# Feed-forward's last output chunks in two token parts, with each norm's mean of squares summed onto all partitions

### Which function is being tuned?

```python
def rms_norm(x, g):
    xf = x.astype(jnp.float32)
    y = xf * lax.rsqrt(jnp.mean(xf * xf, -1, keepdims=True) + EPS)
    return y.astype(x.dtype) * g

def conv_ffn(h, prev, w_in, conv_w, conv_b, w_out):
    up = h @ w_in                                   # 1024 -> 2 x 2816
    full = jnp.concatenate([prev, up], axis=1)
    ...                                             # causal convolution of width 3
    a, b = jnp.split(c, 2, axis=-1)
    y = (jax.nn.gelu(a) * b) @ w_out                # 2816 -> 1024
    return y, full[:, n:]

for l in range(2):
    hp = rms_norm(xp, norm_mix_pre[l])              # layer 0: retention, layer 1: sparse attention
    ...
    xp = xp + rms_norm(mp, norm_mix_post[l])
    fp, cp = conv_ffn(rms_norm(xp, norm_ffn_pre[l]), ...)
    xp = xp + rms_norm(fp, norm_ffn_post[l])
    ...                                             # the same for the sample tokens xs
```

### What does the change do?

The last four output chunks of each feed-forward's second half (`m` from 4 to 7) are computed in two token parts of 288 and 256 columns: all four for part 0, then all four for part 1. The squares of `y` are kept in a tile `squares`, and a part's mean of squares is taken by eight f32 products with a 128x128 matrix of 1/1024 (`sum_part`), so that root and reciprocal run on all 128 partitions and no spreading follows. Behind layer 0 `expanded_norms` is replaced by two plain norms for each part, placed among the remaining products, and the first two input units take tokens of part 0 first. Behind layer 1 the transposes and copies of part 0 stand among the last products. The residual adds of these two norms go from GpSimd and VectorE to VectorE alone. The weights of chunks 6 and 7 get tiles of their own.

```diff
+WHOLE = 4
+PARTS = ((0, 288, 72), (288, 256, 64))
...
-                units.append(("ffn_out", layer, (half, m), 1))
+                units.append(("ffn_out", layer, (half, m), 2 if half and m >= WHOLE else 1))
...
+            def sum_part(i, p):                                             # TensorE
+                pe.wait_ge(part_squared, RH + i + 1)
+                for m in range(DC):
+                    ins = pe.matmul(part_sums(p), mean_all[:, :], squares[:, m, part_of(p)], start=(m == 0), stop=(m == DC - 1))
+                order(ins, part_summed)
...
+            def first_tokens():
+                u = O_IN
+                unit(u)
+                for k in range(DC):
+                    if k == 4:
+                        sample_products(u, xsO)
+                        u = O_IN + 1
+                        unit(u)
+                    pe.wait_ge(h_ready, DC * 3 + k + 1)
+                    for t in range(1, 3):
+                        ins = token_products(u, k, t)
...
+                    if k in (1, 6):
+                        sum_part(2 if k == 1 else 3, 1)
+                sample_products(u, xsO)
...
+                for k in range(DC):
+                    u = O_IN + k // 4
+                    pe.wait_ge(h_ready, DC * 4 + k + 1)
+                    for t in range(3, NT):
+                        ins = token_products(u, k, t)
...
+                for m in range(2, WHOLE):                                   # TensorE, second half of ffn
+                    unit(u1 + m)
+                    feature_chunk(u1 + m, 0, FH, aH, aL)
                 pe.wait_ge(tail_ev, 4 * FH + 1 if layer else 2 * FH + 1)
+                for m in range(WHOLE, DC):
+                    late_product(layer, m, 0)
+                late_product(layer, 4, 1, 0, 4)
+                sum_part(4 * layer, 0)
+                late_product(layer, 4, 1, 4)
+                late_product(layer, 5, 1)
                 if layer == 0:
-                    expanded_norms(n, FIRST_CHUNK[O_IN] - 1, sqf)
+                    late_product(layer, 6, 1, 0, 4)
+                    sum_part(1, 0)
+                    late_product(layer, 6, 1, 4)
+                    late_product(layer, 7, 1)
                     return
-                square_sum(n, DC - 1, sqf)
-                stay_busy(6)
-                spread_rstd(n)
+                late_product(layer, 6, 1)
+                for k in range(0, FH, 4):
+                    turn_out(0, k // 2)
+                    turn_out(0, k // 2 + 1)
+                    late_product(layer, 7, 1, k, min(k + 4, FH))
+                turn_out(0, 6)
+                turn_out(0, 7)
+                sum_part(5, 1)
+                stay_busy(8, gemm[0][:, 0, :])
+                stay_busy(6, gemm[0][:, 0, :])
+                for m in range(DC):
+                    turn_out(1, m)
+                    if m < DC - 2:
+                        stay_busy(2, gemm[0][:, 0, :])
...
+                part_root(4 * layer, 0)                                     # ScalarE, in this order
+                late_square(4, 1)
                 if layer == 0:
-                    expanded_roots(n)
+                    part_square_x(0, 0)
+                    late_square(5, 1)
+                    split_hi(O_IN)
+                    part_root(1, 0)
+                    late_square(6, 1)
+                    part_fill(3, 0)
+                    late_square(7, 1)
+                    split_hi(O_IN + 1)
+                    part_root(2, 1)
+                    part_square_x(1, 1)
+                    part_root(3, 1)
+                    part_fill(4, 1)
+                    return
...
+                part_reciprocal(4 * layer, 0)                               # VectorE, in this order
+                late_sum(4, 1)
+                part_residual(4 * layer, 2 * layer, 0, post)
+                late_sum(5, 1)
+                if layer == 0:
+                    part_reciprocal(1, 0)
+                    split_lo(O_IN)
+                late_sum(6, 1)
+                if layer == 0:
+                    part_fill(1, 0, 3, 0, pre)
+                late_sum(7, 1)
+                if layer == 0:
+                    split_lo(O_IN + 1)
+                part_reciprocal(2 if layer == 0 else 5, 1)
+                part_residual(2 if layer == 0 else 5, 2 * layer + 1, 1, post)
+                if layer == 0:
+                    part_reciprocal(3, 1)
+                    part_fill(3, 1, 4, 1, pre)
...
-            residual(1)                                                     # GpSimd
...
-            residual(3)
```

More of the change, by code:

```diff
@@ L274, in spread_kept @@
                 return SQUARES_AFTER + 17 * self.turn + 17
-        EXPANDED = {3: Expanded(3, 0, (up[0][:, 0, 0:T], up[0][:, 1, 0:T], up[1][:, 0, 0:T], up[1][:, 1, 0:T], gated[:, :])),
-                    5: Expanded(5, 1, tuple(sums_t[:, z, :] for z in range(5)))}
+        EXPANDED = {5: Expanded(5, 0, tuple(sums_t[:, z, :] for z in range(5)))}
         place["at"] = R0
@@ L381, in chunk_added @@
         def chunk_added(eng, post, m):
+            post = POST_OF[post]
             if m in POOLED:
@@ L491, in build_program, with part_of, part_sums, part_scale @@
         PAIRED_AT = ((), (0, 1), (2, 3, 4), (5, 6, 7))
-        FILL_AFTER = [0, E_OUT, F0, O_IN, F1]
+        FILL_AFTER = {1: E_OUT, 2: F0, 5: F1}
         NORM_GAIN = [0, 2, 4, 6, 1, 3, 5, 7]
-        SQUARED_NORMS = [1, 2, 3, 5, 7]
+        SQUARED_NORMS = [1, 2, 5]
+        ROOT_OF = {1: 1, 2: 2, 5: 3, 6: 4}
+        POST_OF = {1: 0, 5: 1}
         def squares_before(n):
             return DC * SQUARED_NORMS.index(n)
+        def part_of(p):
+            first, width, _ = PARTS[p]
+            return slice(first, first + width)
+        def part_sums(p):
+            return misc[:, 3 * p, 0:PARTS[p][1]]
+        def part_scale(p):
+            return part_rr[:, 0:PARTS[p][1]]
+        def late_chunk(layer, m, p):
+            u = (F0 if layer == 0 else F1) + 2 * FH + DC + WHOLE
+            return FIRST_CHUNK[u] + (DC - WHOLE) * p + m - WHOLE
         def queries_of(t, j):
@@ L567, in unit_view @@
             kind, _, n, _ = UNITS[u]
+            if kind == "ffn_out" and t is not raw and n[0] and n[1] >= DC - 2:
+                return (late_wH if t is wH else late_wL)[n[1] - DC + 2][:, :]
             if kind == "ffn_out":
@@ L874, in expanded_norms, with late_product @@
                 stay_busy(10, idle)
+            def sum_part(i, p):
[3 more added lines that the diff above has]
+                order(ins, part_summed)
+            def late_product(layer, m, p, k0=0, k1=FH):
+                u, c = (F0 if layer == 0 else F1) + 2 * FH + DC + m, late_chunk(layer, m, p)
+                if k0 == 0:
+                    if p == 0:
+                        unit(u)
+                    take_slot(c)
+                wh, wl = unit_view(wH, u), unit_view(wL, u)
+                for k in range(k0, k1):
+                    cols = slice(k * P, k * P + P)
+                    for part, (w, x) in enumerate(((wh, aH), (wh, aL), (wl, aH))):
+                        ins = pe.matmul(gemm[c % 2][:, p, 0:PARTS[p][1]], w[:, cols], x[:, k, part_of(p)],
+                                        start=(k == 0 and part == 0), stop=(k == FH - 1 and part == 2))
+                if k1 == FH:
+                    order(ins, gemm_done)
@@ new lines, in first_tokens @@
+            def first_tokens():
[5 more added lines that the diff above has]
+                        u = O_IN + 1
+                        unit(u)
+                    pe.wait_ge(h_ready, DC * 3 + k + 1)
+                    for t in range(1, 3):
+                        ins = token_products(u, k, t)
+                        if k == DC - 1:
+                            order(ins, gemm_done)
+                    if k in (1, 6):
+                        sum_part(2 if k == 1 else 3, 1)
+                sample_products(u, xsO)
+                for c in (FIRST_CHUNK[O_IN], FIRST_CHUNK[O_IN] + 1):
+                    take_slot(c)
+                for k in range(DC):
[3 more added lines that the diff above has]
+                        ins = token_products(u, k, t)
+                        if k == DC - 1:
+                            order(ins, gemm_done)
+                    if k == 3:
+                        order(ins, part_done)
@@ L1152, in ffn_product, with turn_out, ffn @@
                 ins.then_inc(gemm_done, 1)
-            def ffn(layer, fill, n):
+            def turn_out(p, m):
+                n = p * DC + m
+                pe.wait_ge(part_x, RH + DC * (2 + p) + (m + 1 if p else DC))
+                if n >= 2:
+                    pe.wait_ge(out_ev, n - 1)
+                at = 0
+                for t in ((0, 1, 2), (3, 4))[p]:
+                    w = NS if t == 0 else P
+                    ins = turn(misc[0:w, m % 2, at:at + P], xT[:, m, tile_start(t):tile_start(t) + w])
+                    at += P
+                order(ins, out_turned)
+            def ffn(layer, fill):
```

(144 more changed lines are left out.)

76 lines of the change are left out of this document (35 added, 41 removed).

### What does the profiler show before the change?

How to read it: one execution, slowest core, us unless ns; L and a number is a source line. 1 busy time by engine, 2 the same in 40 slices (tenths; PEclk the granted TensorE clock), 3 DMA queues, 4 the chain that set the end, 5 groups by cost and what they waited for, 6 DMA issues and landing times.

```text
span 1612.0 us, 29956 instructions
## 1 busy us (share of the span) xinstructions
PE 1567.7 (97%) x12323; PEld 1401.0 (87%) x12323; DVE 836.5 (52%) x1359; ACT 690.7 (43%) x1311; POOL 229.9 (14%) x574
## 2 busy tenths in 40 slices
PE   8999999999999999998999999999989999999998
PEld 7799989699999999996677566667989999999997
DVE  4855452655532555568234676743585552355523
ACT  5222134555532545432323565655545552355522
POOL 3000001300000000002013444422020000000001
PEclk9999999999999999999999899999999999999999
DMA  7322337023233332322344400033203324233231
GB/s 229 101 81 81 100 80 188 17 83 101 62 95 96 86 97 62 95 70 80 114 132 92 150 9 2 1 119 78 79 27 92 90 60 116 79 96 87 63 86 56
DMA packets 180274, 138.38 MB, mean 86 GB/s; under 512 B 11408, under 2 KB 164272, under 8 KB 180112
## 3 DMA queue, kind: packets, MB, share of 16 engines
q1 hardware_dynamic: 172288, 113.26, 24.4%
q0 software_dynamic: 7888, 23.79, 5.1%
HBM read 128.21 MB, written 13.01 MB: 88 GB/s over the span
## 4 chain that ended last, share of the span: by engine, by line
PE 89%; DVE 6%; ACT 2%; issue 1%; POOL 1%; DMA 0%; POOLq 0%; ACTq 0%; DVEq 0%
PE gemm L1150 42%; PE gemm L714 18%; PE gemm L725 9%; PE misc L683 6%; PE gemm L1290 3%; PE misc L1321 2%; PE misc L888 1%; DVE hL L1909 1%; PE misc L1426 1%; PE gemm L888 1%; PE misc L761 1%; DVE y L1983 1%; DVE y L1969 1%; PE misc L844 1%; PE misc L1315 0%
## 5 line engine op out<-in xcount | busy, mean ns | idle before, releaser
L1898 DVE TENSOR_TENSOR wL<-raw,wH 128x2048 fp32r<-128x2048 f32 (+1 forms) x106 | 219.6, 2072 | 151.0 <-ACT wH L1460 150.8
L1150 PE MATMUL gemm<-hH,wH 128*128 128x272 f32 x1280 | 268.5, 291 | 0.2
L1150 PE MATMUL gemm<-hH,wL 128*128 128x272 f32 x1280 | 264.8, 288 | 0.0
L1150 PE MATMUL gemm<-hL,wH 128*128 128x272 f32 x1280 | 264.0, 288 | 0.0
L1460 ACT ACTIVATE wH<-raw 128x2048 fp32r<-128x2048 f32 (+2 forms) x110 | 185.9, 1690 | 74.0 <-PE gemm L725 37.5
L1150 PEld LDWEIGHTS gemm<-hH,wH 128*128 128x128 f32 x1280 | 200.6, 188 | 6.1 <-issue 4.1
L1150 PEld LDWEIGHTS gemm<-hL,wH 128*128 128x128 f32 x1280 | 201.1, 188 | 0.0
L1150 PEld LDWEIGHTS gemm<-hH,wL 128*128 128x128 f32 x1280 | 199.9, 189 | 0.0
L2262 DVE SCALAR_TENSOR_TENSOR conv<-up,rows_t,conv 128x560 f32<-128x560 f32 x88 | 70.6, 802 | 208.2 <-ACT conv L1460 208.2
L1460 ACT ACTIVATE up<-gemm 128x32 f32<-128x32 f32 (+2 forms) x264 | 66.0, 324 | 175.0 <-PE gemm L1150 153.7
L714 PE MATMUL gemm<-hH,wH 128*128 128x272 f32 (+1 forms) x624 | 132.6, 294 | 0.9 <-issue 0.6
(11 more groups left out here) (416 smaller groups left out, 2725.5 us busy)
## 6 DMA issues: line engine op xcount, KB each, us to landing
raw<-in_f_w_in SPq DMA_DIRECT2D x88, 512.0 KB, 4.9
raw<-in_f_w_out SPq DMA_DIRECT2D x32, 704.0 KB, 4.6
raw<-in_e_w_in SPq DMA_DIRECT2D x12, 1024.0 KB, 5.1
raw<-in_o_w_in SPq DMA_DIRECT2D x10, 1024.0 KB, 5.1
raw<-in_e_w_out SPq DMA_DIRECT2D x4, 1024.0 KB, 6.1
raw<-in_o_w_out SPq DMA_DIRECT2D x16, 256.0 KB, 6.7
pages<-in_cache_cmp POOLq DMA_DIRECT2D x10, 256.0 KB, 4.1
xin<-in_x_prompt SPq DMA_DIRECT2D x4, 512.0 KB, 6.5
```

Of the source, the lines that this page charges most:

```text
L1150: ins = pe.matmul(gemm[odd][:, n, 0:TH], w, x[:, k, n * TH:(n + 1) * TH], start=(k == 0 and part == 0), stop=(k == nk - 1 and part == 2))
L1898: order(dve.tensor_tensor(unit_view(wL, u), unit_view(raw, u), unit_view(wH, u).bitcast(F32), ALU.subtract), lo_ready)
```

### How fast was the old version?

| what | us |
|---|---|
| median of 3 runs (1607.17 to 1611.85) | 1608.97 |
| span of the profiled execution | 1612.0 |
| TensorE busy | 1567.7 (97%) |
| VectorE busy | 836.5 (52%) |
| ScalarE busy | 690.7 (43%) |
| GpSimd busy | 229.9 (14%) |
| layer 0: output chunks of the second half begin | 647.95 |
| layer 0: first matmul of the second input unit (after a wait of 2.15 and the sample products) | 749.67 |
| layer 0: third input unit begins | about 762.4 |
| layer 1: output chunks of the second half begin | 1520.89 |
| layer 1: last copy to `yout` ends, last store issued | 1607.84, 1608.73 |

### What was predicted before the run?

TensorE was taken to bound both changed places: 26 to 32 us of overhead in the first seam against about 24 before, and nearly nothing net at the end. Forecast 1614 us, range 1602 to 1621.

### Faster or slower?

Change in run time: +0.26%.

The kernel with the change took 1616.21 us (median of 20 runs, 1611.6 to 1620.09) against 1611.24 us for the kernel before (20 runs, taken with them): a ratio of 1.0026, 95% interval 1.0014 to 1.0037. It is slower by a quarter of a per cent, 4 to 5 us.

The account below looks back on a forecast made before the run.

Parts of the forecast that it names:

- the band of 0.3%: Whole kernel: the case that its time stays within 0.3% of the kernel before, chance 0.35.
- the likeliest branch: Whole kernel: the case that it gets slower by more than 0.3%, chance 0.43; faster had 0.22.
- A sum of 288 columns costs about 4.1 us, one of 256 about 3.6: Full-width sums on TensorE, eight plain f32 products each: four sums in the first seam take 15 us.
- The reciprocal of 288 columns takes 2.1 us: Norm chain: reciprocal on 288 columns 2.1 us, from 1.00 us measured on 136 columns.
- half-width pieces cost more than half: VectorE's adds, 0.30 us at 136 columns and 0.71 at 544: a part's residual about 7 us, its fill as much.
- Waits of 3 us ahead of part 0's second sum, 4 to 5 ahead of part 1's first, 3 around the last two: First seam: TensorE waits of these sizes, because the norm chains outlast the products meant to cover them.
- Lower-clock restarts like the old ones: First seam: TensorE restarts at a lower clock after waits, as before the change (0.67 in the old stretch); no separate size.
- 26 to 32 us of overhead in the seam against 24: Layer 0's end through the second input unit: sums, waits and restarts total 26 to 32 us, against about 24 before.
- The end: last product 3 us later, tail 3 us shorter, nearly nothing in all: Layer 1's end: a 4.1 us sum and early transposes delay the last product some 3 us; tail shortens about 3.
- The way to the other side: Strongest counter-case: waits mostly covered and clock holding, first seam gains 6 us, end 3, about 1600 us; faster had 0.22.

### Why was the prediction right, and what was mis-sized in it?

The forecast was 1614 us, 5 us slower than the 1609 known then, with 1602 to 1621 as its range; measured were 1616.21 against 1611.24, a ratio of 1.0026 (1.0014 to 1.0037). Direction, size and place were right. The outcome lies just inside the band of 0.3%, which had a chance of 0.35, and not in the likeliest branch, slower by more than that (0.43); the interval reaches over the bound.

**The main cause.** The seam here is the stretch from layer 0's output chunk 0 to layer 1's third input unit. In it the change fills the gap of 14.6 us between layer 0's last product and the first token product, but the four full-width sums that it adds are plain f32 products on TensorE, the engine that bounds it, and hold it for 16.96 us (3.66, 3.77, 6.16 and 3.37; the 6.16 at a lowered clock). What was to be won is spent on them. With the kernel's six full-width sums in fp32r and all else as in the change, the kernel took 1600.87 us, 0.992 of the time before: the seam fell from 118.90 to 108.27 us, 6.2 below the 114.45 before, though the waits (10.5 us) and one stretch at a lowered clock (0.62) were still in it, and layer 1's end fell from 89.95 to 83.9.

The 4 us by which the new seam is longer than the old come from the order of work and the clock. With the sums left plain, the last output chunk's add taken out from behind part 0's fill, and stay-busy products put into two other waits, the four sums held TensorE for 14.1 us at the full clock, the seam came to 114.75 us, level with before, and the kernel took 1.0005 of the time. About 8.5 us in which TensorE waits or runs stay-busy products were left in that seam. How far plain sums would come with those waits removed too is not shown.

That TensorE makes four passes for a true FP32 product is stated by the Trainium skill, "FP8 and Floating Point Precision", section "TensorE Precision Notes". The rows here do not show the passes, only the price: the same eight products of 288 columns held TensorE for 3.66 us (16 instructions in the trace) in plain f32 and 1.06 us (8 instructions) in fp32r, a factor of 3.5.

**Point by point.**

- *A sum of 288 columns costs about 4.1 us, one of 256 about 3.6.* They hold TensorE for 3.66 to 3.77 and 3.37 us at the full clock, 6 to 11% less; the rows, whose modelled ends overlap with the next product, read 4.04 to 4.15 and 3.72. In plain proportion the stay-busy products' 2.40 us for ten of 128 columns give 4.3 and 3.8, not the 4.1 and 3.6 stated, so the forecast was nearer than its working.
- *The reciprocal of 288 columns takes 2.1 us, and half-width pieces cost more than half.* 1.95 us, and 0.45 us for an add of 288 columns against 0.71 for 544 (the forecast's 0.30 for 136 columns is the row of a multiply; the add beside it took 0.29). The Trainium skill, "VectorE: DVE Perf Modes", section on the trn2 errata, gives a fp32 add as (N+151)/0.96 ns; an estimate by it is 0.46 us for 288 and 0.72 for 544, and the trace agrees (0.45 and 0.71). Part 0's residual took 6.5 us and its fill 7.0, where about 7 each were forecast.
- *Waits of 3 us ahead of part 0's second sum, 4 to 5 ahead of part 1's first, 3 around the last two.* 2.06, 3.23, and 0.66 with 1.48. All four were where the forecast put them, and they came out some 30% shorter, 7.4 us against 10 to 11. Two were missed: 0.26 us ahead of the first token product, and 1.55 us ahead of the third input unit, whose weights' low part stands on VectorE behind the adds of the sample rows (it could begin at 763.95 only, with the high part done at 761.2).
- *Lower-clock restarts like the old ones.* There was one in the profiled run: in the stretch around the wait of 3.23 us the granted clock was 0.65, and the sum behind the wait took 6.16 us and not 3.37. The old seam had two, and there eight or nine token products each time started 0.43 us apart and not 0.23, an estimated 3.2 us together, so both seams lose about the same to the clock. With thirteen stay-busy products in that wait the clock stayed at 1.00 and the seam was 2.77 us shorter.
- *26 to 32 us of overhead in the seam against 24.* Of the seam, 66.0 us are feed-forward products (8 at 8.25), 22.3 token products (96 at 0.2325) and 2.1 sample products; the rest was 24.0 before and 28.5 after. Two errors of the forecast partly cancelled in that sum, which was luck: the four sums took 17.0 us and not 15, because one ran at the lowered clock, and the waits 9.2 and not 10 to 11.
- *The end: last product 3 us later, tail 3 us shorter, nearly nothing in all.* The last product came 2.6 us later into its stretch, the tail shrank by 3.8, and the end gained 1.2. With layer 1's end alone in two parts, the kernel took 0.9986 of the time before (0.9972 to 1.0).
- *The way to the other side, 1600 us, if the waits were covered and the clock held.* The figure was reached, but not by that way: with the late add moved and TensorE kept busy in two waits the kernel only came level (1612.27 us, 1.0005 of the time before). It took the sums' price to get to 1600.87. The forecast named that price, but its other side left it standing; whether covering every wait would also get there was not run.

### What carries over to other kernels?

To fill a wait on the bounding engine, first add up what the filling work itself costs on that engine: here 17 us of plain f32 sums went into a gap of 14.6. A reduction on TensorE that replaces a narrow one and a spread was cheap here only with fp32r operands (a row of 1.2 us against 4.0), which is open where their rounding can be borne. In a chain across three engines, look where the last piece of the second part stands in the slower engine's queue: an add of 0.42 us behind a fill that had nothing to do with it cost a wait of 3.2 us and, by the clock, 2.8 more. Moving it is not worth all of that: 2.2 us of the wait came back ahead of the next sum.

### What was not expected of the hardware?

The same wait did not always lower TensorE's clock. Ahead of part 0's second sum TensorE idled 2.06 us in four kernels; the sum behind it took 4.15 us in the change and with the stay-busy products placed elsewhere, and the clock stayed at 1.00 with the sums in fp32r, but the sum took 5.84 us with the late add moved, at a granted clock of 0.80 in the stretch from 711.9 to 720.5. A wait of 2.85 us in that kernel was followed by no low clock (3.72 us for the sum), while one of 2.15 us in the kernel before was (0.64 from 748.6 to 753.3). What decides between them is not settled here. Runs of the changed kernel differ by 8 us among themselves (1611.6 to 1620.09), and their mean granted clock goes with it: 0.989 in one with a span of 1616.5 us, 0.994 in one of 1609.9.
